# A one-core decoder layer: the first two u tiles split in an earlier stage, and a tile's products regrouped

## The chip, the core and the metric

The kernel runs on one core of a Trainium2 chip. The metric is the device time of one execution in microseconds; of several runs the median counts. Engines are named as in the profile: PE (TensorE), ACT (ScalarE), DVE (VectorE), POOL (GpSimd), SP (SyncE, which here only issues transfers). PEld is PE's weight load, which overlaps its products.

## The reference

One decoder layer over 512 tokens of width 1024: a mixer (gated delta net and sparse attention), an output projection, and a feed-forward with expert retrieval, in float32. What matters here is the beginning of that feed-forward. `h` is the normalised stream; its query `qy = h @ w_query` scores two sets of 128 keys for each of 8 heads, the best 16 x 16 pairs choose experts, and the chosen rows of two tables of 16384 rows, u and v, are used:

```python
qy = (xb @ w_query).reshape(n_tok, PEER_HEADS, 2, half)
s1 = jnp.einsum('nhd,hkd->nhk', qy[:, :, 0], sub_keys_1).astype(F32)
...
u = expert_u[eidx]
vv = expert_v[eidx]
act = jax.nn.gelu(jnp.einsum('nhkd,nd->nhk', u, xb).astype(F32), approximate=False)
return jnp.einsum('nhk,nhkd->nd', (gates * act).astype(vv.dtype), vv)
```

## The kernel before, in words

**Dense instead of gathered.** For the first 384 tokens the kernel multiplies all of u: 128 tiles of 128 experts x 1024, each with the 384 columns of h. The last 128 tokens ("own") gather their rows instead: POOL issues 128 indirect transfers (`gather`, issued from line 2083), DVE makes a dot product with each row (`take_dot`, line 1763).

**Split operands.** A product of float32 quality is made of three: every operand is split into a high part (a copy in the PE's reduced float32, by ACT) and a low part (what is left, a subtraction by DVE or POOL). A tile takes for each of its 8 chunks high x high, high x low and low x high (lines 1983 to 1985), 24 products of 384 columns, summed in one PSUM bank.

**The two stages.** Class `Tail` (line 379) is the end of the mixer's stage: 8 tiles of the output projection and 16 tiles of the query, `scalar` (line 424) and `vector` (line 458) being its programs on ACT and DVE. ACT splits weight tile i (`split`), DVE makes its low part (`w_rest`), PE multiplies, ACT stores the result (`store`); the last two stores stand at the end of ACT's program. SP's program ends with the loads of the keys and of the first four u tiles into `raw` (`first_tiles`, line 2121, issued at 547.5 to 549.9 us in the profile). Then all engines meet and the stage's semaphores are cleared.

`route_stage` (line 1487) follows. Each engine has a `step` for tile e, and `run` (line 1553) calls it in four parts: 64 tiles in which DVE chooses experts (phase 0, 4 bodies of 16), a bridge of 4, 48 tiles in which PE also places gates by one-hot products (phase 1, the second and third body in a hardware loop), and 12 at the end (phase 2). For tile e:

- ACT (line 1672) waits for the load and until PE has finished tile e - 2 (`first`), writes `u_hi[e % 2]`, counts `u_high`; then it applies gelu to tile e - 2 and counts `active`.
- The low part is made from `u_high` on: by POOL for tiles 0 to 67 (`low`, line 1727; from tile 17 on one gather stands behind each, and a gather waits for the dot four before it), by DVE for the rest (line 1758).
- PE (line 1957) first does the scores of a head if there are any (line 1968), waits for the low part (`low_wait`, line 1579) and for the bank (`active`), and makes the 24 products; the last counts `first`.
- SP (line 1589) loads tile e when the low part of tile e - 4 is made, and stores the gelu's output.

DVE in phase 0 is busy with the choice of experts for four groups of tokens, and with the dots of the rows gathered. The next stage, `value_layer` (line 1325), multiplies by v in the same manner and reuses `u_hi` and `u_lo` as its buffers.

The one order that the regrouping touches is PE's:

```python
low_wait(pe, phase, i, j)
...
for c in range(DC):
    mm(bank, u_hi[:, j % 2, cols], hi[:, c, 0:TD], start=c == 0, stop=False)
    mm(bank, u_hi[:, j % 2, cols], lo[:, c, 0:TD], start=False, stop=False)
    last = mm(bank, u_lo[:, j % 2, cols], hi[:, c, 0:TD], start=False, stop=c == DC - 1)
```

## Time and profile before

| | us |
|---|---|
| median of 3 runs | 1762.79 (1762.23 to 1765.77) |
| the profiled execution | 1763.67 |
| its span in the trace | 1761.9 |
| PE busy (share of the span) | 1666.0 (95%) |
| DVE busy | 1365.6 (78%) |
| ACT busy | 683.2 (39%) |
| POOL busy | 552.9 (31%) |

All durations of the trace belong to the profiled execution. The span is counted from its first instruction to its last; the execution's own time is 1.8 us longer. Products are pipelined, so their rows overlap: the spacing of their starts tells their price, and the modelled end of one reaches past the start of the next. In the trace the mixer's stage ends near 567 us, `route_stage` reaches to about 1205, the value layer to the end. "Idle before" in brackets is the time in which the engine had nothing running, and after the arrow stands what ended it.

### The profile page before, as it was taken

The page shows a single profiled execution, that of the slowest core. Times are in us where ns is not written, and L with a number is a line of the kernel's source. Part 1 is how long each engine was busy: PE and PEld are TensorE (multiplying, and loading weights), DVE is VectorE, ACT ScalarE, POOL GpSimd, SP SyncE. Part 2 cuts the span into 40 slices and gives each one's busy share as a digit, 9 for nine tenths or more (in the row PEclk, how much of TensorE's full clock was granted, in tenths as well). Part 3 has the DMA queues.
Part 4 walks back from the last instruction along what each step waited for, and adds up shares of the span by engine and source line. Part 5 has one row for each costly group of instructions (what it writes and reads, how often), then busy time and mean ns, then how long its engine had stood idle before and what let it go on. Part 6 is the DMA issues. An engine that isn't in the chain of part 4 may idle for free. (4 is left out here: it accounts for less than half of the span.)

```text
span 1761.9 us, 29202 instructions
## 1 busy us (share of the span) xinstructions
PE 1666.0 (95%) x10471; PEld 1516.2 (86%) x10471; DVE 1365.6 (78%) x2505; ACT 683.2 (39%) x1057; POOL 552.9 (31%) x393
## 2 busy tenths in 40 slices
PE   7998887968998999999999999999999999999997
PEld 4876675545777999999999999999999999999996
DVE  6743577777642589999899998957888888888885
ACT  5474223245332243443344444433333333333333
POOL 5000000004420467878723332323333233222220
PEclk9999997879999999999999999999999999999999
DMA  3321010001223468888779888889999999999992
GB/s 129 103 73 56 1 38 1 25 24 37 96 84 120 140 201 280 277 276 270 259 271 328 320 316 286 330 311 393 397 378 358 384 378 375 381 351 337 361 342 98
DMA packets 149145, 404.50 MB, mean 230 GB/s; under 512 B 14100, under 2 KB 71700, under 8 KB 145592
## 3 DMA queue, kind: packets, MB, share of 16 engines
q1 hardware_dynamic: 108728, 243.86, 40.9%
q0 software_dynamic: 36864, 134.23, 20.0%
q10 hardware_dynamic: 3456, 25.17, 3.6%
q8 instruction: 54, 0.88, 0.2%
q14 instruction: 43, 0.35, 0.1%
HBM read 350.77 MB, written 52.44 MB: 229 GB/s over the span
## 5 line engine op out<-in xcount | busy, mean ns | idle before, releaser
L1983 PE MATMUL bank<-hi_parts,rt_u_hi 128*128 128x384 f32 x1024 | 351.8, 344 | 10.2 <-POOL rt_u_lo L1729 9.4
L1468 PE MATMUL bank<-rt_w_hi,rt_u_hi 128*128 128x384 f32 x1024 | 342.4, 334 | 2.8 <-DVE rt_w_lo L1410 2.7
L1985 PE MATMUL bank<-hi_parts,rt_u_lo 128*128 128x384 f32 x1024 | 343.7, 336 | 0.0
L1984 PE MATMUL bank<-lo_parts,rt_u_hi 128*128 128x384 f32 x1024 | 343.7, 336 | 0.0
L1470 PE MATMUL bank<-rt_w_hi,rt_u_lo 128*128 128x384 f32 x1024 | 342.1, 334 | 0.0
L1469 PE MATMUL bank<-rt_w_lo,rt_u_hi 128*128 128x384 f32 x1024 | 342.1, 334 | 0.0
L1681 ACT ACTIVATE rt_u_hi<-raw 128x1024 fp32r<-128x1024 f32 x128 | 135.7, 1061 | 367.9 <-PE bank L1985 366.3
L1374 ACT ACTIVATE rt_u_hi<-raw 128x1024 fp32r<-128x1024 f32 x128 | 135.8, 1061 | 322.1 <-PE bank L1470 306.7
L2083 POOL DMA_INDIRECT h<-u_rows_dram,own_experts x128 | 170.1, 1329 | 252.5 <-DVE own_waste L1767 238.7
L2089 POOL DMA_INDIRECT qy<-v_dram,own_experts x128 | 131.3, 1026 | 356.9 <-DVE qy L1428 350.9
L1729 POOL TENSOR_TENSOR rt_u_lo<-raw,rt_u_hi 128x1024 fp32r<-128x1024 f32 x68 | 168.4, 2477 | 143.6 <-ACT rt_u_hi L1681 143.4
L1410 DVE TENSOR_TENSOR rt_u_lo<-raw,rt_u_hi 128x1024 fp32r<-128x1024 f32 x128 | 156.7, 1224 | 73.0 <-ACT rt_u_hi L1374 72.9
L1983 PEld LDWEIGHTS bank<-hi_parts,rt_u_hi 128*128 128x128 f32 x1024 | 193.5, 189 | 13.5 <-POOL rt_u_lo L1729 12.6
L1468 PEld LDWEIGHTS bank<-rt_w_hi,rt_u_hi 128*128 128x128 f32 x1024 | 192.2, 188 | 4.1 <-DVE rt_u_lo L1410 3.3
L1984 PEld LDWEIGHTS bank<-lo_parts,rt_u_hi 128*128 128x128 f32 x1024 | 193.7, 189 | 0.0
L1985 PEld LDWEIGHTS bank<-hi_parts,rt_u_lo 128*128 128x128 f32 x1024 | 193.3, 189 | 0.0
L1469 PEld LDWEIGHTS bank<-rt_w_lo,rt_u_hi 128*128 128x128 f32 x1024 | 192.2, 188 | 0.0
L1470 PEld LDWEIGHTS bank<-rt_w_hi,rt_u_lo 128*128 128x128 f32 x1024 | 192.2, 188 | 0.0
L1428 DVE SCALAR_TENSOR_TENSOR qy<-qy,own_weights 128x1024 f32<-128x1024 f32 x128 | 163.7, 1279 | 0.1
L1767 DVE SCALAR_TENSOR_TENSOR own_waste<-h,bank 128x1024 bf16<-128x1024 f32 x104 | 126.6, 1217 | 7.4 <-issue 3.6
L1760 DVE TENSOR_TENSOR rt_u_lo<-raw,rt_u_hi 128x1024 fp32r<-128x1024 f32 x60 | 73.4, 1223 | 32.1 <-ACT rt_u_hi L1681 27.1
L1894 DVE TENSOR_TENSOR qy<-qy,rt_piece 128x1024 bf16<-128x1024 bf16 x144 | 91.0, 687 | 5.2 <-DVE qy L1889 0.2
(345 smaller groups left out, 2696.5 us busy)
## 6 DMA issues: line engine op xcount, KB each, us to landing
raw<-u_dram SPq DMA_DIRECT2D x128, 512.0 KB, 4.1
raw<-v_dram SPq DMA_DIRECT2D x128, 512.0 KB, 7.0
active_scratch<-rt_act SPq DMA_DIRECT2D x128, 192.0 KB, 5.8
gates_scratch<-front ACTq DMA_DIRECT2D x12, 1024.0 KB, 7.3
gates_scratch<-back ACTq DMA_DIRECT2D x12, 1024.0 KB, 8.1
front<-gates_scratch SPq DMA_DIRECT2D x8, 1536.0 KB, 11.4
front<-active_scratch SPq DMA_DIRECT2D x64, 192.0 KB, 9.2
back<-active_scratch SPq DMA_DIRECT2D x64, 192.0 KB, 8.0
```

What stands on the lines that cost most here:

```text
L1374: nc.scalar.activation(v_hi[:, par, :], raw[:, j, :], ACT.Copy).then_inc(v_high, 1)
L1410: nc.vector.tensor_tensor(out, a, high.bitcast(F32), ALU.subtract).then_inc(done, 1)
L1428: nc.vector.scalar_tensor_tensor(own, ring[:, j, :], w_own[:, bass.ds(e, 1)], own, ALU.mult, ALU.add).then_inc(added, 1)
L1468: mm(bank, v_hi[:, j, cols], w_hi[:, j, :], start=start, stop=False)
L1469: mm(bank, v_hi[:, j, cols], w_lo[:, j, :], start=False, stop=False)
L1470: last = mm(bank, v_lo[:, j, cols], w_hi[:, j, :], start=False, stop=stop)
L1681: a(u_hi[:, j % 2, :], raw[:, j % 4, :], ACT.Copy).then_inc(u_high, 1)
L1729: nc.gpsimd.tensor_tensor(u_lo[:, e % 2, :], raw[:, e % 4, :], u_hi[:, e % 2, :].bitcast(F32), ALU.subtract).then_inc(u_low, 1)
L1983: mm(bank, u_hi[:, j % 2, cols], hi[:, c, 0:TD], start=c == 0, stop=False)
L1984: mm(bank, u_hi[:, j % 2, cols], lo[:, c, 0:TD], start=False, stop=False)
L1985: last = mm(bank, u_lo[:, j % 2, cols], hi[:, c, 0:TD], start=False, stop=c == DC - 1)
L2083: t.nc.gpsimd.indirect_dma_start(out=u_ring[:, k % RING, :], out_offset=None, in_=u_rows, in_offset=bass.IndirectOffsetOnAxis(ap=eidx[:, k ...
```

## The change

Two parts. First, ACT makes the high parts of u tiles 0 and 1 at the end of the tail, after the split of the query's last weight tile and the store of the query's tile 13, and ahead of the stores of its tiles 14 and 15; DVE makes the two low parts after its last `w_rest`. `route_stage` leaves both out on ACT and POOL. The buffers `u_hi` and `u_lo` lie, for this, where the first rows of `proj` are, which the mixer no longer uses by then; `u_high` and `u_low` are allocated outside the stages. Second, for every tile PE waits for `u_high`, makes the 16 products with `u_hi`, then waits for the low part and makes the 8 products with `u_lo`.

```diff
@@ class Tail
+        self.u, self.u_hi, self.u_lo, self.u_in = u, u_hi, u_lo, ahead["u"]
+        self.u_high, self.u_low = ahead["u_high"], ahead["u_low"]
@@ Tail.scalar
         for i in range(self.OUT + 6, self.N):
             self.split(act, i)
             store(i - 2 - self.OUT)
+        for e in range(2):
+            act.wait_ge(self.u_in[e], 16)
+            f(self.u_hi[:, e, :], self.u[:, e, :], ACT.Copy).then_inc(self.u_high, 1)
         for q in (2 * PH - 2, 2 * PH - 1):
             store(q)
@@ Tail.vector
         for i in range(self.OUT + 6, self.N):
             w_rest(i)
+        for e in range(2):
+            dve.wait_ge(self.u_high, e + 1)
+            tt(self.u_lo[:, e, :], self.u[:, e, :], self.u_hi[:, e, :].bitcast(F32), ALU.subtract).then_inc(self.u_low, 1)
@@ route_stage
-    u_high, u_low, u_low_late, first, active = (
-        t.sem("rt_" + k) for k in ("u_high", "u_low", "u_low_late", "first", "active"))
+    u_high, u_low = ahead["u_high"], ahead["u_low"]
+    u_low_late, first, active = (t.sem("rt_" + k) for k in ("u_low_late", "first", "active"))
...
-        u_hi, u_lo = sb("u_hi", [P, 2, D], F32R), sb("u_lo", [P, 2, D], F32R)
@@ route_stage, ACT's step
-                    act.wait_ge(ld_u[j % 4], 16 * (turn(phase, i, j) + 1))
                     fresh = head and phase == 0 and j < 2
                     if not fresh:
+                        act.wait_ge(ld_u[j % 4], 16 * (turn(phase, i, j) + 1))
                         act.wait_ge(first, e - 1)
-                    a(u_hi[:, j % 2, :], raw[:, j % 4, :], ACT.Copy).then_inc(u_high, 1)
-                    if not fresh:
+                        a(u_hi[:, j % 2, :], raw[:, j % 4, :], ACT.Copy).then_inc(u_high, 1)
                         old = not (head and phase == 0 and j < 6)
@@ route_stage, POOL
-                for e in range(BODY + 1):
+                for e in range(2, BODY + 1):
                     low(e)
@@ route_stage, PE's step
-                    low_wait(pe, phase, i, j)
+                    pe.wait_ge(u_high, e + 1)
                     if not (head and phase == 0 and j < 2):
                         pe.wait_ge(active, e - 1)
                     bank = t.bank[j % 2][:, 0:TD]
+                    chunk = [slice(c * P, (c + 1) * P) for c in range(DC)]
                     for c in range(DC):
-                        cols = slice(c * P, (c + 1) * P)
-                        mm(bank, u_hi[:, j % 2, cols], hi[:, c, 0:TD], start=c == 0, stop=False)
-                        mm(bank, u_hi[:, j % 2, cols], lo[:, c, 0:TD], start=False, stop=False)
-                        last = mm(bank, u_lo[:, j % 2, cols], hi[:, c, 0:TD], start=False, stop=c == DC - 1)
+                        mm(bank, u_hi[:, j % 2, chunk[c]], hi[:, c, 0:TD], start=c == 0, stop=False)
+                        mm(bank, u_hi[:, j % 2, chunk[c]], lo[:, c, 0:TD], start=False, stop=False)
+                    low_wait(pe, phase, i, j)
+                    for c in range(DC):
+                        last = mm(bank, u_lo[:, j % 2, chunk[c]], hi[:, c, 0:TD], start=False, stop=c == DC - 1)
                     last.then_inc(first, 1)
@@ build
+            place = nc.sbuf_base
             proj = inner.enter_context(nc.sbuf_tensor("proj", [P, NPROJ, PAD + T + 1], F32))
+            u_parts = nc.alloc_sbuf_tensor_at("rt_u_parts", [P, 4, D], F32R, offset=place)
+            u_hi, u_lo = u_parts[:, 0:2, :], u_parts[:, 2:4, :]
...
         with ExitStack() as peer:
+            peer.enter_context(nc.sbuf_tensor("u_parts_place", [P, 4, D], F32))
```

## Rows read from the trace of the kernel before

**Rows 1.** Waits of PE, 560 to 900 us: us in total, times, longest us.

```profile
PE bank L1983 <- POOL rt_u_lo L1729: 9.4, 7, 3.2
```

**Rows 2.** Timeline at the stage change: start, us, engine, line, operation; in brackets idle before.

```profile
566.77 0.39 PE L551 MATMUL bank<-hi_parts,conv_parts 128*128 128x512 f32 x1
...
569.41 0.89 PE L1968 MATMUL bank<-front,qy 128*128 128x128 f32 x4 [2.25 <-PEq L141]
572.93 0.69 PE L1983 MATMUL bank<-hi_parts,rt_u_hi 128*128 128x384 f32 x1 [2.62 <-POOL rt_u_lo L1729]
...
578.87 0.61 PE L1968 MATMUL bank<-front,qy 128*128 128x128 f32 x4
...
569.39 2.00 ACT L1681 ACTIVATE rt_u_hi<-raw 128x1024 fp32r<-128x1024 f32 x2 [1.59 <-PEq L141]
...
570.53 4.67 POOL L1729 TENSOR_TENSOR rt_u_lo<-raw,rt_u_hi 128x1024 fp32r<-128x1024 f32 x2 [71.55 <-ACT rt_u_hi L1681]
```

**Rows 3.** Windows at the stage change: busy per engine, then PEclk, DMA share, GB/s.

```profile
569.50:570.00 0.50, 0.50 (x4) 0.50 (x4) 0.23 (x2) 0.50 (x1) 0.00 (x0) 0.74 0.00 0
...
576.50:577.00 0.50, 0.50 (x4) 0.50 (x4) 0.00 (x0) 0.00 (x0) 0.00 (x0) 0.93 0.48 172
```

**Rows 4.** The query's end: ScalarE's timeline, and one window (columns as before).

```profile
556.99 0.58 ACT L434 ACTIVATE qy<-bank 128x512 f32<-128x512 f32 x1
561.59 0.60 ACT L434 ACTIVATE qy<-bank 128x512 f32<-128x512 f32 x1 [4.02 <-PE bank L551]
...
558.00:559.00 1.00, 1.00 (x6) 0.81 (x5) 0.34 (x1) 0.00 (x0) 0.00 (x0) 1.00 0.01 4
```

**Rows 5.** Timeline of one plain tile: its split, its low part, PE's first product.

```profile
616.41 1.06 ACT L1681 ACTIVATE rt_u_hi<-raw 128x1024 fp32r<-128x1024 f32 x1 [2.72 <-PE bank L1985]
...
617.55 2.40 POOL L1729 TENSOR_TENSOR rt_u_lo<-raw,rt_u_hi 128x1024 fp32r<-128x1024 f32 x1 [1.76 <-ACT rt_u_hi L1681]
...
620.32 0.33 PE L1983 MATMUL bank<-hi_parts,rt_u_hi 128*128 128x384 f32 x1
```

**Rows 6.** Timeline of PE: first products of tiles 11 and 15.

```profile
624.48 0.33 PE L1983 MATMUL bank<-hi_parts,rt_u_hi 128*128 128x384 f32 x1
...
642.35 0.45 PE L1983 MATMUL bank<-hi_parts,rt_u_hi 128*128 128x384 f32 x1 [0.56 <-POOL rt_u_lo L1729]
```

**Rows 7.** Timeline before tile 49: the gather, the low part, PE's first product.

```profile
792.11 1.69 POOL L2083 DMA_INDIRECT h<-u_rows_dram,own_experts  x1 [2.62 <-DVE own_waste L1767]
793.83 2.37 POOL L1729 TENSOR_TENSOR rt_u_lo<-raw,rt_u_hi 128x1024 fp32r<-128x1024 f32 x1
...
796.25 0.45 PE L1983 MATMUL bank<-hi_parts,rt_u_hi 128*128 128x384 f32 x1 [1.80 <-POOL rt_u_lo L1729]
```

**Rows 8.** Tile 65: PE's timeline, and a window (columns as before).

```profile
870.06 0.67 PE L1983 MATMUL bank<-hi_parts,rt_u_hi 128*128 128x384 f32 x1 [3.19 <-POOL rt_u_lo L1729]
...
873.50:874.00 0.50, 0.50 (x5) 0.50 (x4) 0.50 (x1) 0.00 (x0) 0.38 (x1) 0.97 1.05 401
```

**Rows 9.** Timeline of VectorE: its last idle before, and at, tile 68.

```profile
699.28 1.22 DVE L1767 SCALAR_TENSOR_TENSOR own_waste<-h,bank 128x1024 bf16<-128x1024 f32 x1 [1.03 <-issue]
...
881.41 1.23 DVE L1760 TENSOR_TENSOR rt_u_lo<-raw,rt_u_hi 128x1024 fp32r<-128x1024 f32 x1 [3.27 <-ACT rt_u_hi L1681]
```

**Rows 10.** Timeline at the loop's return: VectorE at tile 100, PE at tile 101.

```profile
1062.98 1.23 DVE L1760 TENSOR_TENSOR rt_u_lo<-raw,rt_u_hi 128x1024 fp32r<-128x1024 f32 x1 [4.26 <-issue]
...
1071.03 0.44 PE L1983 MATMUL bank<-hi_parts,rt_u_hi 128*128 128x384 f32 x1 [0.77 <-DVE rt_u_lo L1760]
```

**Rows 11.** Timeline of PE: a tile's edge in each of two loops.

```profile
1409.73 0.33 PE L1470 MATMUL bank<-rt_w_hi,rt_u_lo 128*128 128x384 f32 x1
1409.91 0.33 PE L1468 MATMUL bank<-rt_w_hi,rt_u_hi 128*128 128x384 f32 x1
...
1014.16 0.42 PE L1983 MATMUL bank<-hi_parts,rt_u_hi 128*128 128x384 f32 x1
1014.42 0.34 PE L1984 MATMUL bank<-lo_parts,rt_u_hi 128*128 128x384 f32 x1
```

More of the change, by code:

```diff
@@ L385, with __init__ @@
     OUT, LEAD, N = DC, 4, DC + 2 * PH
-    def __init__(self, t, x, mix, hi, lo, x_hi, x_lo, qy, raw, whi, wlo, inv, w_out, w_query):
+    def __init__(self, t, x, mix, hi, lo, x_hi, x_lo, qy, raw, whi, wlo, inv, w_out, w_query, u, u_hi, u_lo, ahead):
         self.t, self.x, self.mix, self.hi, self.lo, self.x_hi, self.x_lo = t, x, mix, hi, lo, x_hi, x_lo
@@ L1484, in value_layer, with route_stage @@
     return sync, split, follow, scalar, gpsimd, clear, vector, tensor
-def route_stage(t, qy, y, hi, lo, raw, front, back, u_d, gates_d, active_d, v_d, eidx, w_own, ahead):
+def route_stage(t, qy, y, hi, lo, raw, front, back, u_hi, u_lo, u_d, gates_d, active_d, v_d, eidx, w_own, ahead):
     nc = t.nc
@@ L2118, in build @@
         ahead = {"u": [nc.alloc_semaphore(name=f"rt_u_loaded{i}") for i in range(4)],
-                 "keys": nc.alloc_semaphore(name="rt_keys")}
+                 "keys": nc.alloc_semaphore(name="rt_keys"),
+                 "u_high": nc.alloc_semaphore(name="rt_u_high"), "u_low": nc.alloc_semaphore(name="rt_u_low")}
         def first_tiles(sp):
@@ L2131, in build @@
             w_parts = [conv_parts[:, k * H:(k + 1) * H, :].rearrange("p (s c) t -> p s (c t)", s=2) for k in (1, 2)]
-            tail = Tail(t, x, y, hi, lo, rough_hi, rough_lo, qy, weights, *w_parts, proj[:, 8, 0:T], a["w_out"], a["w_query"])
+            tail = Tail(t, x, y, hi, lo, rough_hi, rough_lo, qy, weights, *w_parts, proj[:, 8, 0:T], a["w_out"], a["w_query"],
+                        raw, u_hi, u_lo, ahead)
             mixer_stage(t, proj, conv, y, hi_rows, lo_rows, qy, raw_rows, front_rows, tail,
@@ L2144, in build @@
             ahead["act"] = [half[:, spread + j * TD:spread + (j + 1) * TD] for half in (front, back) for j in range(2)]
-            route_stage(t, qy, y, hi, lo, raw, front, back, a["u"], a["gates"], a["active"], a["v"], eidx, w_own, ahead)
+            route_stage(t, qy, y, hi, lo, raw, front, back, u_hi, u_lo, a["u"], a["gates"], a["active"], a["v"], eidx, w_own, ahead)
         final_stage(t, x, V_FIN, a["out"])
```

## The prediction

> **What bounds the kernel now.** I read four views, in this order. The page's first part gives TensorE (PE) 95% of the span, so the kernel is bound by PE and only PE's holes can pay. The waits of PE in the stretch the change touches (560 to 900 us, the first 68 of the 128 u tiles, whose low parts GpSimd makes) show seven waits for a low part, 9.4 us in all, the longest 3.2 [rows 1]. The timelines then say where they sit and who was late. At the stage change PE ends the query at about 567.0, is let through at 569.41, does one pair of scores and then waits 2.62 us, while ScalarE splits tiles 0 and 1 and GpSimd takes 4.67 us for their two low parts [rows 2]. The rest lies later: 0.56 before tile 15, 1.80 before tile 49, 3.19 before tile 65 [rows 6 to 8], and, by difference from 9.4, 1.2 in three more. Last, the granted clock: 0.74 in the half microsecond from 569.5, so falling there to the lower level, and 0.93 in the one from 576.5, so back [rows 3].
>
> A plain tile takes 624.48 - 620.32 = 4.16 us [rows 5, 6], 0.1735 per product. Its low part is ready only 1.06 us (ScalarE) and 2.40 us (GpSimd) after tile e-2 ends: 617.55 + 2.40 = 619.95, and tile e starts at 620.32 [rows 5]. So 0.37 us of slack, and any lengthening of GpSimd's operation, or any gather ahead of it in GpSimd's queue that waits for VectorE, stops PE.
>
> **Part one, the split of tiles 0 and 1 moved into the query.** ScalarE gets two splits of about 1 us, VectorE two subtractions of 1.23 us (the same operation as at tile 68 [rows 9]), GpSimd loses two of 2.3 [rows 2]. On ScalarE they stand behind the store that ends at 556.99 + 0.58 = 557.57 and ahead of the one that starts at 561.59, after 4.02 us of idle [rows 4]: 2.1 us fit. They wait for loads, and all DMA is over in the 558 window (0.01 busy) [rows 4]: even from 558.0 ScalarE is done by 560.2, VectorE by about 561.5. Behind the waiting ScalarE stand only the last two stores, behind VectorE nothing, and PE is on its own products till 567.0. Cost nothing; were the loads 2 us later, the store at 561.59 would slip, which no product waits for. SP's queue keeps its order, but its loads of tiles 4 and 5 no longer wait for tiles 0 and 1: nothing else is in flight there.
>
> Gain: PE goes from the scores (end 570.30) into tile 0 instead of at 572.93: 2.6 us. The clock: tile 0 now takes 578.87 - 572.93 = 5.94, that is 1.78 over 4.16, since it is at 1.2 GHz for 3.6 us. At tile 65 PE also came back from a hole to 1.2 GHz, and had 2.4 GHz again in the window at 873.5, 3.4 us after it resumed at 870.06 [rows 8]. If it has it as soon after 569.41, tile 0 runs slow from 570.3 to 572.9, and loses 1.3 instead of 1.8. Bounds: 2.6 less 0.5 (it stays low longer) to 2.6 + 1.8 (no fall); I take **2.9**, by the row at 870, the nearest.
>
> **Part two, high products first.** PE now needs the low part 16 x 0.1735 = 2.8 us after a tile's start, so the slack grows from 0.37 to 3.1 us. The bank, the number of products and the weight loads stay. Added: one more wait on a semaphore per tile, in front of the ninth last product. No row has a wait between two products of one tile; the nearest have them between tiles. Across a tile's edge in the value layer, with two waits on counters in a loop, the spacing is 0.18 as inside; after the one-hot products the first product takes 0.26 instead of 0.17 [rows 11]. So 0 to 0.09 per tile; I take 0, the edge of the same kind of products.
>
> Which holes close? Up to 645 all of them: (642.35 - 624.48) - 4 x 4.16 = 1.2 us in tiles 11 to 14 [rows 6]. So everything that follows runs 2.9 + 1.2 = 4.1 us earlier, VectorE too: till 699.28 its dots wait for gathers [rows 9], which GpSimd issues behind the low parts, hence at PE's pace. From there to 878 VectorE has no idle row. It is then its own clock, 4.1 us early, and GpSimd's gathers, each waiting for a dot, hang on it. Before tile 49 the gather waited 2.62 us for VectorE and the low part came behind it, done at 796.20; PE began at 796.25 [rows 7]. With the change that low part is done 4.1 us earlier and PE may have its 2.8 us of high products behind it: PE can be **4.1 + 2.8 = 6.9** us early there, no more. The waits till there (1.2 in three small ones, 1.80) would give about 7.1, so the cap just holds. At tile 65 the same repeats: the hole of 3.19 does not vanish, it moves into the middle of the tile, because PE, now 6.9 us early, waits for a gather that is 4.1 early. I expect a wait of some 4 us there in front of the low products, the clock low after it as now, and still 6.9 us.
>
> What is late next: VectorE at tile 68, where it begins to make the low parts. It waits 3.27 us for ScalarE there now [rows 9], so it is free at 878.14, or 874.0 with its 4.1; ScalarE's split is then ready at 881.41 - 6.9 = 874.5. It just holds. One more hole: at the loop's return VectorE stands 4.26 us with nothing to wait for, and PE loses 0.77 at tile 101 for the low part [rows 10]; with 2.8 us more that closes: **0.9** with what the modelled product end covers. Nothing after that changes.
>
> Sum: 6.9 + 0.9 = 7.8 us. The profiled execution took 1763.67 (span 1761.9), 0.9 above the median of 1762.79; the three runs reach from 1762.23 to 1765.77. 1762.8 - 7.8 = **1755.0**.
>
> **Rivals.** (a) VectorE swallows it. If its dots don't follow the gathers before 699, or its own operations lengthen beside GpSimd's shifted ones, it comes to tile 68 unshifted, and PE's lead is worth the 3.27 us that VectorE had to spare there, plus 0.9: 4.2 us, 1758.6; with less to spare, 3 us, 1759.8. For it: VectorE is without idle for 180 us. Against it: its wait at 699.28 is on a transfer. (b) The clock is not lost. PE's idle ahead of the scores is only 2.25 us [rows 2]; with no second hole the fall at 569.5 may not come (4.4 at the start instead of 2.9), nor the one at tile 65 if PE's lead is smaller (1.7 us, half speed for 3.4 us): 11.0 us, 1751.8. Against it: the 0.74 row was measured with only the 2.25 us hole behind it [rows 3]. The Trainium skill (TensorE: Matmul & The Clock Gate, section "Why this matters for your kernels") warns of idle gaps longer than the 2.25 us left here; by that page the clock would stay up at the start and the time be 1753.5. The row speaks against it, so I keep the fall. (c) Slower: the wait inside the tile stops the next weights from being loaded ahead. Price 0.09 in each of 128 tiles [rows 11], 11.5 us, less 7.8: 1766.5. It decides from 0.06 us per tile on. Against it: a satisfied wait at a tile's edge costs nothing in the same rows. (d) The moved split doesn't do what it says, because the tail's end or the stage's entry is later by as much: then 1.2 + 2.8 + 0.9 = 4.9, 1757.9.
>
> **Numbers.** Forecast 0.55, (a) 0.17, (b) 0.15, (d) 0.08, (c) 0.05. A measurement of this kernel tells 0.2% (3.5 us) from no change, so faster means below 1759.3. The forecast, (b), (d) and two thirds of (a) lie there: 0.55 + 0.15 + 0.08 + 0.11 = 0.89, less some for a sum of small holes: 0.84. Same takes the rest of (a), 0.12; slower 0.04. The range runs from (b) to (a)'s worse end, 1751.8 to 1759.8.
>
> **What would show it.** Tile 0's first product at about 570.3 right behind the scores; 0.9 clock by 573; no wait of PE for a low part before tile 49; one inside tile 65 of about 4 us, in front of its low products; VectorE's wait at tile 68 shrunk to under 1 us; no idle at tile 101; the spacing between high and low products 0.17 to 0.18. Wrong if that spacing is 0.25, if PE waits for one-hot operands of VectorE in tiles 68 to 72, or if the first product still starts past 572.

## The result, and the profile after

The changed kernel takes 1749.68 us (median of 12 runs, 1745.99 to 1755.17). The kernel before, measured beside it, takes 1759.15 (12 runs, 1753.53 to 1765.77), not the 1762.79 of the three runs that the prediction started from. The ratio is 0.9943, 95% interval 0.9926 to 0.996: 10.0 us of 1759, between 7.0 and 13.0. The profiled execution took 1751.43, with a span of 1749.7.

**A ruler first.** The two profiled executions part before the change does anything: the scores that open the second stage start at 569.41 before [rows 2] and at 564.48 after. The moved split stands ahead of these scores, in the tail; but the tail is as long in both. From PE's first product with a low weight part in it (first row before, second after) to the scores it is 569.41 - 407.64 = 161.8 us before and 564.48 - 402.71 = 161.8 after, so the 4.9 us lie ahead of the tail.

```profile
407.64 0.40 PE L551 MATMUL bank<-hi_parts,conv_parts 128*128 128x512 f32 x1
```

```profile
402.71 0.40 PE L560 MATMUL bank<-hi_parts,conv_parts 128*128 128x512 f32 x1
```

All that follows is measured from the scores. S is the time from them to the end of the span: 1761.9 - 569.41 = 1192.5 before, 1749.7 - 564.48 = 1185.2 after, a drop of 7.3 us.

The waits of PE after, 560 to 900 us (us in total, times, longest us), for [rows 1]:

```profile
PE bank L1994 <- POOL rt_u_parts L1736: 2.7, 2, 2.6
...
PE bank L1975 <- DVE rt_work L1790: 1.3, 1, 1.3
PE bank L2014 <- ACT rt_gate L1678: 1.2, 1, 1.2
PE bank L2014 <- DVE qy L1901: 0.7, 1, 0.7
```

Waits for GpSimd's low parts fell from 9.4 us in seven to 2.7 in two, and stand now in front of the low products (line 1994), inside a tile. Two waits for VectorE are new (1.3 and 0.7). The 1.2 us for ScalarE's gates are not: before has the same wait at 906.81, outside this window.

The timeline of after at the stage change, with the tail's two new steps, for [rows 2, 4]:

```profile
552.52 2.00 ACT L459 ACTIVATE rt_u_parts<-raw 128x1024 fp32r<-128x1024 f32 x2
...
556.64 0.60 ACT L437 ACTIVATE qy<-bank 128x512 f32<-128x512 f32 x1 [2.12 <-PE bank L560]
...
553.61 2.36 DVE L503 TENSOR_TENSOR rt_u_parts<-raw,rt_u_parts 128x1024 fp32r<-128x1024 f32 x2 [0.21 <-ACT rt_u_parts L459]
...
564.48 0.89 PE L1975 MATMUL bank<-front,qy 128*128 128x128 f32 x4 [2.25 <-PEq L141]
565.02 0.67 PE L1990 MATMUL bank<-hi_parts,rt_u_parts 128*128 128x384 f32 x1
...
569.20 0.33 PE L1991 MATMUL bank<-lo_parts,rt_u_parts 128*128 128x384 f32 x1
569.37 1.55 PE L1994 MATMUL bank<-hi_parts,rt_u_parts 128*128 128x384 f32 x8
```

The moved split costs the tail nothing: ScalarE's share is done at 554.52, and its next store still waits 2.12 us for PE. Tile 0 starts 0.54 us after the scores (before: 572.93 - 569.41 = 3.52). From its last high product to its first low one PE spaces 569.37 - 569.20 = 0.17 us, as between any two products: the added wait is free when it is satisfied. The clock fell and came back as forecast (windows of after; columns as in [rows 3]):

```profile
565.00:565.50 0.50, 0.50 (x4) 0.50 (x4) 0.02 (x1) 0.00 (x0) 0.00 (x0) 0.50 0.61 74
...
568.50:569.00 0.50, 0.50 (x4) 0.50 (x3) 0.00 (x0) 0.00 (x0) 0.00 (x0) 1.00 0.28 107
```

Tiles 49 and 52 in after, POOL and PE, for [rows 7]:

```profile
781.75 1.70 POOL L2092 DMA_INDIRECT h<-u_rows_dram,own_experts  x1 [3.75 <-DVE own_waste L1774]
783.47 2.40 POOL L1736 TENSOR_TENSOR rt_u_parts<-raw,rt_u_parts 128x1024 fp32r<-128x1024 f32 x1
...
785.92 1.66 PE L1994 MATMUL bank<-hi_parts,rt_u_parts 128*128 128x384 f32 x8 [0.16 <-POOL rt_u_parts L1736]
...
798.07 0.71 PE L1975 MATMUL bank<-front 128*128 128x128 f32 x4 [1.27 <-DVE rt_work L1790]
```

And tile 65 with what follows, for [rows 8, 9]:

```profile
855.79 1.69 POOL L2092 DMA_INDIRECT h<-u_rows_dram,own_experts  x1 [5.81 <-DVE own_waste L1774]
857.51 2.36 POOL L1736 TENSOR_TENSOR rt_u_parts<-raw,rt_u_parts 128x1024 fp32r<-128x1024 f32 x1
...
859.92 1.66 PE L1994 MATMUL bank<-hi_parts,rt_u_parts 128*128 128x384 f32 x8 [2.58 <-POOL rt_u_parts L1736]
...
870.38 1.22 DVE L1767 TENSOR_TENSOR rt_u_parts<-raw,rt_u_parts 128x1024 fp32r<-128x1024 f32 x1
...
874.81 1.50 PE L2014 MATMUL bank<-qy 128*128 128x128 bf16 x24 [0.73 <-DVE qy L1901]
```

Windows of after in the same stretch:

```profile
858.00:861.00 3.00, 1.08 (x6) 1.08 (x7) 2.93 (x5) 0.00 (x0) 2.84 (x2) 1.00 0.60 175
...
849.00:876.00 27.00, 23.69 (x151) 23.06 (x150) 26.55 (x33) 10.60 (x14) 14.70 (x8) 1.00 0.71 228
```

The wait of tile 65 moved into the tile, 2.58 us; GpSimd's low part stands behind a gather that waited 5.81 us for VectorE. VectorE is busy 26.55 of 27 us here. At 870.38 it begins the low part of tile 68, without idle time before it, and behind that PE waits for VectorE's one-hot operands.

The last place is the value layer. PE's waits there for VectorE's low part (`rt_w_lo`) grew from 2.7 us in two to 4.1 in three. VectorE stands without a wait at its loop's turn, 3.22 us after and 1.80 before, and in after PE waits for it right behind (first two rows after, the last one before):

```profile
1225.29 0.56 DVE L1447 TENSOR_TENSOR rt_w<-front,back 128x384 f32<-128x384 f32 x1 [3.22 <-issue]
...
1227.60 0.41 PE L1477 MATMUL bank<-rt_w_hi,rt_u_parts 128*128 128x384 f32 x1 [1.28 <-DVE rt_w_lo L1419]
```

```profile
1237.60 0.56 DVE L1438 TENSOR_TENSOR rt_w<-front,back 128x384 f32<-128x384 f32 x1 [1.80 <-issue]
```

### The profile page after: what moved, and what is told of

Same layout as the page of the kernel before. It is cut to its first block and busy times, and to the rows that moved or that the text cites. A ratio compares the mean times of both kernels' runs of the same rounds, so it can differ in the third digit from the quotient of the medians.

```text
span 1749.7 us, 29234 instructions
## 1 busy us (share of the span) xinstructions
PE 1658.3 (95%) x10471; PEld 1510.9 (86%) x10471; DVE 1369.7 (78%) x2507; ACT 682.9 (39%) x1057; POOL 547.8 (31%) x391
## 5 line engine op out<-in xcount | busy, mean ns | idle before, releaser
L1990 PE MATMUL bank<-hi_parts,rt_u_parts 128*128 128x384 f32 x1024 | 350.4, 342 | 0.0
L1477 PE MATMUL bank<-rt_w_hi,rt_u_parts 128*128 128x384 f32 x1024 | 342.4, 334 | 4.2 <-DVE rt_w_lo L1419 4.1
L1991 PE MATMUL bank<-lo_parts,rt_u_parts 128*128 128x384 f32 x1024 | 343.2, 335 | 0.0
L1479 PE MATMUL bank<-rt_w_hi,rt_u_parts 128*128 128x384 f32 x1024 | 342.1, 334 | 0.0
L1478 PE MATMUL bank<-rt_w_lo,rt_u_parts 128*128 128x384 f32 x1024 | 342.1, 334 | 0.0
L1689 ACT ACTIVATE rt_u_parts<-raw 128x1024 fp32r<-128x1024 f32 x126 | 133.7, 1061 | 360.6 <-PE bank L1994 338.4
L1383 ACT ACTIVATE rt_u_parts<-raw 128x1024 fp32r<-128x1024 f32 x128 | 135.8, 1061 | 322.7 <-PE bank L1479 308.2
L1419 DVE TENSOR_TENSOR rt_u_parts<-raw,rt_u_parts 128x1024 fp32r<-128x1024 f32 x128 | 156.7, 1224 | 74.7 <-ACT rt_u_parts L1383 65.2
L1994 PE MATMUL bank<-hi_parts,rt_u_parts 128*128 128x384 f32 x1024 | 198.5, 334 | 2.7 <-POOL rt_u_parts L1736 2.7
L1477 PEld LDWEIGHTS bank<-rt_w_hi,rt_u_parts 128*128 128x128 f32 x1024 | 192.2, 188 | 5.6 <-DVE rt_u_parts L1419 5.0
L1991 PEld LDWEIGHTS bank<-lo_parts,rt_u_parts 128*128 128x128 f32 x1024 | 193.3, 189 | 0.0
L1990 PEld LDWEIGHTS bank<-hi_parts,rt_u_parts 128*128 128x128 f32 x1024 | 193.3, 189 | 0.0
L1478 PEld LDWEIGHTS bank<-rt_w_lo,rt_u_parts 128*128 128x128 f32 x1024 | 192.3, 188 | 0.0
L1479 PEld LDWEIGHTS bank<-rt_w_hi,rt_u_parts 128*128 128x128 f32 x1024 | 192.3, 188 | 0.0
L1994 PEld LDWEIGHTS bank<-hi_parts,rt_u_parts 128*128 128x128 f32 x1024 | 179.2, 188 | 3.4 <-POOL rt_u_parts L1736 3.4
L1767 DVE TENSOR_TENSOR rt_u_parts<-raw,rt_u_parts 128x1024 fp32r<-128x1024 f32 x60 | 73.3, 1222 | 28.9 <-ACT rt_u_parts L1689 28.9
```

What stands on the lines that cost most here:

```text
L1383: nc.scalar.activation(v_hi[:, par, :], raw[:, j, :], ACT.Copy).then_inc(v_high, 1)
L1419: nc.vector.tensor_tensor(out, a, high.bitcast(F32), ALU.subtract).then_inc(done, 1)
L1477: mm(bank, v_hi[:, j, cols], w_hi[:, j, :], start=start, stop=False)
L1478: mm(bank, v_hi[:, j, cols], w_lo[:, j, :], start=False, stop=False)
L1479: last = mm(bank, v_lo[:, j, cols], w_hi[:, j, :], start=False, stop=stop)
L1689: a(u_hi[:, j % 2, :], raw[:, j % 4, :], ACT.Copy).then_inc(u_high, 1)
```

## The experiments

One table for all profiled executions, read from PE's timeline and the span. The first column is when the scores start; tiles 1, 73 and 127 are their first products, counted from there; the value layer is the span less tile 127's start.

| kernel | scores | tile 1 | tile 73 | tile 127 | value layer | S | span |
|---|---|---|---|---|---|---|---|
| before | 569.4 | 9.8 | 344.3 | 631.2 | 561.3 | 1192.5 | 1761.9 |
| before, again | 558.6 | 9.7 | 343.9 | 630.8 | 559.9 | 1190.7 | 1749.3 |
| after | 564.5 | 6.6 | 335.9 | 622.4 | 562.8 | 1185.2 | 1749.7 |
| after, again | 564.3 | 6.6 | 335.3 | 621.3 | 561.3 | 1182.7 | 1746.9 |
| split ahead alone | 561.3 | 6.6 | 343.7 | 631.5 | 559.8 | 1191.3 | 1752.6 |
| order alone | 564.8 | 6.9 | 335.3 | 621.1 | 562.0 | 1183.1 | 1747.9 |
| order alone, again | 563.3 | 7.1 | 336.3 | 622.1 | 562.7 | 1184.8 | 1748.1 |
| after, short dots | 563.8 | 6.6 | 329.9 | 616.6 | 563.6 | 1180.2 | 1744.0 |
| after, short low parts | 563.3 | 6.6 | 329.9 | 616.4 | 561.6 | 1178.0 | 1741.3 |
| before, short low parts | 568.9 | 10.0 | 333.3 | 619.9 | 562.6 | 1182.5 | 1751.4 |
| after, scores later | 561.3 | 6.6 | 338.3 | 625.0 | 562.4 | 1187.4 | 1748.7 |
| after, longer bridge | 564.9 | 6.6 | 328.3 | 622.1 | 565.7 | 1187.9 | 1752.8 |
| after, both of these | 563.1 | 6.6 | 334.0 | 628.1 | 565.3 | 1193.4 | 1756.5 |
| after, gathers later | 561.3 | 6.6 | 335.4 | 622.0 | 561.0 | 1183.1 | 1744.4 |
| order alone, gathers later | 563.5 | 6.9 | 335.7 | 621.5 | 564.2 | 1185.7 | 1749.2 |
| after, gathers and scores later | 565.3 | 6.6 | 335.2 | 621.7 | 565.4 | 1187.1 | 1752.4 |
| before, gathers later | 563.9 | 9.7 | 342.8 | 629.3 | 561.0 | 1190.4 | 1754.3 |

(With the longer bridge, tiles 68 to 71 have no one-hot products and four later tiles have them instead, so its tile 73 doesn't compare.)

**The two halves.** Theory: VectorE's pace caps what PE gains; rival: the halves add up as the prediction's terms do. Part one alone keeps the old order of products:

```diff
-                    pe.wait_ge(u_high, e + 1)
+                    low_wait(pe, phase, i, j)
...
-                    low_wait(pe, phase, i, j)
...
+                        mm(bank, u_hi[:, j % 2, cols], hi[:, c, 0:TD], start=c == 0, stop=False)
+                        mm(bank, u_hi[:, j % 2, cols], lo[:, c, 0:TD], start=False, stop=False)
+                        last = mm(bank, u_lo[:, j % 2, cols], hi[:, c, 0:TD], start=False, stop=c == DC - 1)
```

> The changed kernel with a tile's products in the old order, so part one alone. I count S, from the second stage's first scores to the end of the span: 1761.9 - 569.41 = 1192.5 us before, 1749.7 - 564.48 = 1185.2 changed. My theory (PE's holes close until VectorE sets the pace; what came before the stage change is scatter of the clock): only the start is won, 3.2 us, and VectorE and GpSimd shift with PE, so the holes before tiles 15, 49 and 65 stay, some 6.7 us of waits for GpSimd's low part. S 1188.8 to 1190.0, ratio to the kernel before about 0.998. Rival (the two parts simply add, and the rest of the measured 10 us is a real gain ahead of the stage change that comes with part one): ratio 0.996 or lower, and the first scores 3 us or more earlier than before in the timed runs' clocks too.

Measured: 1759.07 (12 runs) against 1760.3, ratio 0.9988 (0.9973 to 1.0003); S 1191.3. It gets its 3.2 us at the start (tile 1 at 6.6 for 9.8) and has none left at tile 127 (631.5 against 631.2 and 630.8). PE's timeline and the window behind it show where most of it went:

```profile
860.76 0.69 PE L1990 MATMUL bank<-hi_parts,rt_u_parts 128*128 128x384 f32 x1 [4.92 <-POOL rt_u_parts L1736]
```

The window:

```profile
860.00:863.00 3.00, 2.24 (x7) 2.24 (x8) 2.90 (x4) 0.00 (x0) 2.82 (x3) 0.50 0.65 202
```

The wait before tile 65 grew from 3.19 [rows 8] to 4.92, with a clock at the lower level behind it.

Part two alone is the diff's lines on PE's step, put into the kernel before, and nothing else; ScalarE and GpSimd split tiles 0 and 1 in the second stage as before.

> The kernel before with the products regrouped, so part two alone. My theory: the start is won almost whole without part one, since tile 0's high products can begin about 1.1 us after the stage's entry, when ScalarE has split the tile, and GpSimd's low part is made under them; some 1 us of the 7.3 is missing. S 1185.5 to 1187.0, ratio about 0.9965. Rival (the parts add): S about 1188.4 (7.3 less the 3.2 of the start), ratio 0.9977.

Measured: 1749.69 (6 runs), ratio 0.9946 (0.9925 to 0.9966), the changed kernel's own time. Tile 1 starts 6.9 us after the scores, against 9.8 before and 6.6 with both parts: at the start PE needs only ScalarE's high parts, and the two low parts come while it makes the 16 high products.

```profile
564.81 0.90 PE L1968 MATMUL bank<-front,qy 128*128 128x128 f32 x4 [2.25 <-PEq L141]
565.90 0.69 PE L1983 MATMUL bank<-hi_parts,rt_u_hi 128*128 128x384 f32 x1 [0.19 <-ACT rt_u_hi L1681]
```

Both parts close the same hole, so the second closes nothing. With S 2.1 below that of both parts, the moved split even seemed to cost something; the second executions below take that back.

**Who holds the low parts.** Two kernels leave work out of the changed one, to free VectorE or GpSimd:

```diff
-                    take_dot(k, k % RING, 16 * (k // RING + 1))
+                    r, part = k % RING, slice(0, 64)
...
+                    d.scalar_tensor_tensor(waste[:, part], ring[:, r, part], 1.0, h_tok[:, part], ALU.mult, ALU.mult,
+                                           accum_out=dots[:, k:k + 1]).then_inc(dot, 1)
```

> The changed kernel with VectorE's 48 dot products of the first 64 tiles made over 64 of the 1024 columns (their values are then not the reference's): some 50 us less work for VectorE there, the transfers all the same. My theory (VectorE's pace limits the gain from tile 49 on): PE's waits at tiles 49, 52, 65 and 69 go, together 4.2 us of the ledger, S 1180.0 to 1181.5. Rival (GpSimd's own operations or the transfers limit it): the waits of PE for GpSimd's low part stay over 2 us and S within 1 us of 1185.2.

Measured: S 1180.2. A dot of 64 columns takes 221 ns instead of 1220, and no wait of PE for a low part, for the scores' banks or for one-hot operands is left: tile 73 starts at 329.9 instead of 335.9. GpSimd's subtractions and the transfers are all still there, so it was VectorE's time that held PE.

```diff
-                    nc.gpsimd.tensor_tensor(u_lo[:, e % 2, :], raw[:, e % 4, :], u_hi[:, e % 2, :].bitcast(F32),
+                    part = slice(0, P)
+                    nc.gpsimd.tensor_tensor(u_lo[:, e % 2, part], raw[:, e % 4, part], u_hi[:, e % 2, part].bitcast(F32),
```

> The changed kernel with GpSimd's low part made for 128 of the 1024 columns of tiles 2 to 67 (the rest of u_lo is left as it was, so the result is not the reference's). My theory: VectorE lost its lead because its two-input operations run longer beside GpSimd's subtraction: its four halvings of 128x512 went from 452 ns each before to 2220 ns. With GpSimd's operation short they fall under 700 ns, VectorE gets 5 us or more back by tile 65, and PE's waits from tile 49 to 69 shrink by at least half: S 1181 to 1183. Rival (they are longer for another reason, such as a transfer or their place in the code): they stay above 1500 ns, and S within 1 us of 1185.2.

Measured: S 1178.0, lower than expected; tile 73 at 329.9 too. VectorE's halvings (each adds the second half of its rows to the first; here the groups of its lines by form, 560 to 880 us: busy us, mean ns; before, after, after with short low parts) tell why GpSimd's work costs VectorE time:

```profile
L1818 DVE TENSOR_TENSOR back<-back 128x2048 bf16<-128x2048 bf16 x4 | 7.9, 1979 | 0.0
L1818 DVE TENSOR_TENSOR back<-back 128x1024 bf16<-128x1024 bf16 x8 | 7.7, 965 | 0.3
...
L1818 DVE TENSOR_TENSOR back<-back 128x512 bf16<-128x512 bf16 x4 | 1.8, 452 | 0.1
```

```profile
L1825 DVE TENSOR_TENSOR back<-back 128x1024 bf16<-128x1024 bf16 x8 | 10.0, 1250 | 0.3
...
L1825 DVE TENSOR_TENSOR back<-back 128x512 bf16<-128x512 bf16 x4 | 8.9, 2220 | 0.1
...
L1825 DVE TENSOR_TENSOR back<-back 128x2048 bf16<-128x2048 bf16 x4 | 7.9, 1978 | 0.0
```

```profile
L1826 DVE TENSOR_TENSOR back<-back 128x2048 bf16<-128x2048 bf16 x4 | 4.9, 1221 | 0.0
...
L1826 DVE TENSOR_TENSOR back<-back 128x512 bf16<-128x512 bf16 x4 | 1.9, 473 | 0.1
```

The mean of 2220 mixes one addition of 0.47 us with three of 2.8, the short time and GpSimd's own 2.4 together. One of the three (timeline of after, VectorE and GpSimd):

```profile
791.61 2.82 DVE L1825 TENSOR_TENSOR back<-back 128x512 bf16<-128x512 bf16 x1
...
791.70 2.39 POOL L1736 TENSOR_TENSOR rt_u_parts<-raw,rt_u_parts 128x1024 fp32r<-128x1024 f32 x1
```

The change moved these meetings onto the small halvings: 26.8 us in the three rows of after against 17.4 before. The Trainium skill (SBUF — State Buffer, section "Who interferes with whom") says that a VectorE operation with both inputs in SBUF contends with a GpSimd operation that reads SBUF, that the lock is exclusive, and that the order of issue decides which of the two is blocked. The length of the wait agrees. The order can't be told from the starts that the trace shows: in before, GpSimd again starts 0.09 us behind VectorE (802.04 and 801.95), and there VectorE takes 0.46 and GpSimd 2.64.

The same in the kernel before, from the third tile on:

```diff
-                    nc.gpsimd.tensor_tensor(u_lo[:, e % 2, :], raw[:, e % 4, :], u_hi[:, e % 2, :].bitcast(F32),
+                    part = slice(0, D if e < 2 else P)
+                    nc.gpsimd.tensor_tensor(u_lo[:, e % 2, part], raw[:, e % 4, part], u_hi[:, e % 2, part].bitcast(F32),
```

> The kernel before, with GpSimd's low parts from the third tile on made for 128 of the 1024 columns only; what is left out: the other 896 columns of these tiles' low parts, so the products with them are of stale data, while every matmul, load and gather stays. S is the time from the first scores matmul of the second stage to the end of the span (before 1192.5, after 1185.2). Theory: all that the new order of products is worth beyond the first tile is the GpSimd subtraction that it hides, so with short subtractions the old order loses nothing either: no wait of TensorE for GpSimd's low parts behind tile 1, the clock whole at tile 65, and S = 1192.5 less 3.0 (tiles 12 to 46), 2.4 (48 and 49), 3.9 (65 with its clock) and 1.0 (101) = 1182.2, between 1181 and 1184. The 128x2048 halvings of VectorE fall below 1400 ns from 1979, since they too lie beside GpSimd's subtraction in the kernel before. Rival: the order is worth something of its own (weights, spacing), and S stays above 1186.

Measured: S 1182.5, by the sum 1182.2; the 128x2048 halvings 1221 ns. From tile 1 to tile 127 it takes 619.9 - 10.0 = 609.9 us, the changed kernel with the same edit 616.4 - 6.6 = 609.8. So the order of products has no worth of its own: beyond the start it is worth the GpSimd operations that it hides.

**Moving the waits about.** First the wait at tile 52:

```diff
-                    if phase == 0 and j < PH:
-                        h = j
+                    late = phase == 0 and i >= 2
+                    if phase == 0 and (j < 4 or 4 + late <= j < PH + late):
+                        h = j if j < 4 else j - late
```

> The changed kernel, with the scores of the last four heads placed one tile later in the loop's bodies from the third on, so that tile 52 does not wait for VectorE's top-two of the route. The wait of 1.3 us at tile 52 (1.55 us with what follows it) goes in every theory. Theory: TensorE's wait inside tile 65 is set by GpSimd, which waits for VectorE's dot products, and VectorE goes by its own clock there; then the 1.55 us come back as a longer wait inside tile 65 (2.6 grows to about 4.1) and S stays at 1184.7 to 1185.6. Rival: VectorE follows TensorE's scores, moves with them, and S falls by the whole of it, to 1183.4 to 1184.0.

Measured: S 1187.4, slower than either theory. The wait at tile 52 went, the one inside tile 65 grew to 5.21 (timeline of POOL and PE, then a window):

```profile
854.83 1.69 POOL L2093 DMA_INDIRECT h<-u_rows_dram,own_experts  x1 [6.68 <-DVE own_waste L1774]
...
858.96 2.93 PE L1995 MATMUL bank<-hi_parts,rt_u_parts 128*128 128x384 f32 x8 [5.21 <-POOL rt_u_parts L1736]
```

The window:

```profile
858.00:861.00 3.00, 2.04 (x6) 2.05 (x7) 2.90 (x4) 0.00 (x0) 2.82 (x3) 0.57 0.54 169
```

The gather is let go 854.83 - 561.27 = 293.6 us after the scores, in after 291.3. The theory had VectorE at its own clock; it was fed its scores later and became 2.3 us later itself.

```diff
-    BRIDGE = 4
+    BRIDGE = 8
...
-                    gather(e - BODY)
-                for k in range(START[1] - BODY, EARLY_DOTS + RING):
+                    if e < NB * BODY + RING:
+                        gather(e - BODY)
+                for k in range((NB - 1) * BODY + RING, EARLY_DOTS + RING):
```

> The changed kernel, with GpSimd making the low parts of four more tiles at the start of the one-hot phase (eight in place of four), so that VectorE is freed of four subtractions of 1.23 us there. Theory: TensorE's waits at tiles 69 and 71 (1.1 us together) and its loss at tile 101 against the order-only kernel (0.75 us) are VectorE's lateness in that phase; they go, and S is 1183.2 to 1184.3, if the waits of the value layer do not grow by it. Rival: the value layer's waits for VectorE's low parts take it back (they are behind VectorE's own idle at the turn of the phase), and S stays at 1184.8 to 1185.5.

Measured: S 1187.9, a miss: tile 127 is where it was (622.1), and the value layer is longest of all (565.7), with a wait of PE that the profile puts down to nothing and a clock that is low behind it (timeline, then windows):

```profile
859.56 2.93 PE L1995 MATMUL bank<-hi_parts,rt_u_parts 128*128 128x384 f32 x8 [2.57 <-POOL rt_u_parts L1736]
...
1194.30 0.66 PE L1477 MATMUL bank<-rt_w_hi,rt_u_parts 128*128 128x384 f32 x1 [2.90 <-issue]
```

```profile
858.00:861.00 3.00, 1.44 (x4) 1.44 (x5) 2.93 (x5) 0.00 (x0) 2.83 (x3) 0.69 0.64 182
...
1196.00:1199.00 3.00, 3.00 (x11) 3.00 (x11) 1.50 (x2) 1.99 (x4) 0.00 (x0) 0.50 1.02 415
```

Both diffs together:

> Both edits together: later scores and eight bridge tiles. Theory: the second edit pays, the first only moves its wait to tile 65, and S is 1183.0 to 1184.3, a ratio of about 0.9935 to the kernel before. Rival: both pay in full, S is 1181.5 to 1182.5 (0.992). Third: neither, 1185.2 (0.994).

Measured: ratio 0.9979 (0.9966 to 0.9993; 12 runs), S 1193.4: worse than each alone, and none of the three theories.

Then the gather ahead of the low part of tile 65, moved behind it:

```diff
                     low(e)
-                    gather(e - BODY)
-                for k in range(START[1] - BODY, EARLY_DOTS + RING):
+                    if e > BODY + 1:
+                        gather(e - BODY - 1)
+                for k in range(START[1] - BODY - 1, EARLY_DOTS + RING):
```

> The changed kernel, with GpSimd issuing each gather of the expert's rows one low part later, so that the low part of tile 65 no longer stands behind a gather that waits 5.8 us for VectorE's dot products. Theory: that place in GpSimd's order is the whole cause of the wait of 2.6 us inside tile 65 (and of the 0.4 us lost at tile 49); both go, nothing takes them back, and S (first scores matmul of the second stage to the end of the span; before 1192.5, after 1185.2) is 1181.7 to 1182.6. Rival one: VectorE's dot products now wait for their rows, VectorE falls behind and tiles 52, 69 and 71 wait longer for it: S 1184 to 1186. Rival two, from the experiment with later scores: whatever TensorE gains ahead of tile 65 comes back there or behind it with more than its own size: S above 1186.

Measured: ratio 0.9949 (0.9931 to 0.9967; 6 runs), no better than the change. S 1183.1 lies between the theory and the first rival, and its timeline holds both:

```profile
858.72 1.66 PE L1995 MATMUL bank<-hi_parts,rt_u_parts 128*128 128x384 f32 x8 [0.64 <-POOL rt_u_parts L1736]
...
868.05 1.67 PE L1995 MATMUL bank<-hi_parts,rt_u_parts 128*128 128x384 f32 x8 [0.74 <-DVE rt_u_parts L1768]
...
871.21 1.50 PE L2015 MATMUL bank<-qy 128*128 128x128 bf16 x24 [1.49 <-DVE qy L1902]
```

Tile 65 no longer waits, as the theory said; tiles 66 and 68 and the one-hot products ahead of tile 69 wait instead, the last two for VectorE, and tile 73 starts at 335.4 as before the edit.

The same diff on the order alone:

> The order of products alone (no split ahead of the stage), with the gathers one low part later. Theory: the same 2.85 us as in the changed kernel, from the order-only kernel's 1183.1: S 1180.0 to 1180.8, and the split ahead is still worth nothing on top. Rival: the order-only kernel's lead over the changed kernel was chance at the turns of VectorE's loops (its idle there differs by over 1 us from kernel to kernel with no edit near it), and S is 1181.5 to 1183, no better than the changed kernel with the same edit.

Measured: ratio 0.9953 (0.9935 to 0.9971; 6 runs), tile 73 at 335.7, tile 127 at 621.5, and a value layer of 564.2: S 1185.7, neither theory nor rival.

With the scores' diff in addition, on the changed kernel:

> The changed kernel with the gathers one low part later and the scores of the last four heads one tile later, the edit that alone made the wait inside tile 65 grow to 5.2 us. Theory: that growth was again the low part behind the waiting gather, so with both edits the wait at tile 52 goes and does not come back: S 1180.0 to 1181.3. Rival: VectorE gets its scores later and is later itself, and tiles 68 to 72 wait for it: S 1182.5 to 1186.

Measured: tile 73 at 335.2, tile 127 at 621.7, S 1187.1: the rival's side and beyond its range, and again by the value layer (565.4).

The gathers' diff alone, on the kernel before:

> The kernel before, with the gathers one low part later. Theory: the two long waits of the kernel before (1.8 us at tile 49, 3.2 us at tile 65 with 1.2 us of low clock behind it) were low parts behind waiting gathers, and go without any change in the order of products: S = 1192.5 less 2.1 and 4.5, 1185.5 to 1186.5, as good as the change. The short waits of about half a microsecond at tiles 14, 18, 30, 34 and 46 stay. Rival: GpSimd is late there anyway, because its subtraction comes behind ScalarE's high part, and S stays above 1189.

Measured: S 1190.4, the rival's side. Tile 49's hole went as the theory said (the short waits, which the trace of before has at tiles 15, 30, 43 and 59, not where the theory put them, mostly stayed); the one of tile 65 came a tile later:

```profile
867.22 0.44 PE L1984 MATMUL bank<-hi_parts,rt_u_hi 128*128 128x384 f32 x1 [2.24 <-POOL rt_u_lo L1729]
```

Seven executions, of the changed kernel, of its order alone and of their versions with later gathers, put tile 73 at 335.2 to 336.3, whichever of the waits ahead of it they remove. Only the three kernels in which VectorE or GpSimd does less come below, at 329.9 to 333.3 (the longer bridge aside). In these seven VectorE begins the low part of tile 68 at 305.1 to 306.3 after the scores (870.38 - 564.48 = 305.9 in the execution shown). So VectorE sets tile 73, and PE's holes ahead of it are only places where the same lateness shows.

**The same kernels a second time.** What was open: whether the 10.0 us measured, against 7.3 in the traces, is a larger effect or a different level.

> The kernel before, unchanged, in a second profiled execution. Theory: the second stage repeats itself, so S is 1192.0 to 1193.0 again (1192.5), TensorE waits for GpSimd's low parts 9.4 us in seven waits again, and what differs from run to run lies ahead of it: the first scores begin anywhere from 561 to 569. Rival: S itself scatters by 2 us or more, and then one pair of profiles cannot size the change.

Measured: S 1190.7, 1.3 under the theory's 1192.0 and just short of the rival's 2; the waits for GpSimd 9.0 us in six. The scores start at 558.6, 10.8 us sooner than in the first execution, with the same instructions ahead of them.

> The changed kernel, unchanged, in a second profiled execution. Theory: S is 1184.7 to 1185.7 again (1185.2), with the wait inside tile 65 of 2.6 us and TensorE's clock whole behind it. Rival: S scatters; in particular the clock falls behind the wait inside tile 65, as it did behind the same wait in the kernel with the longer bridge, and S is 1186.4 or more.

Measured: S 1182.7, under the theory by 2, though the clock did fall behind the wait of tile 65, as the rival had it:

```profile
858.89 2.93 PE L1994 MATMUL bank<-hi_parts,rt_u_parts 128*128 128x384 f32 x8 [2.57 <-POOL rt_u_parts L1736]
```

The window:

```profile
858.00:861.00 3.00, 2.11 (x7) 2.11 (x8) 2.90 (x4) 0.00 (x0) 2.82 (x3) 0.57 0.60 167
```

Tile 73 is none the later for it (335.3): PE loses time to the clock at tile 65, and in exchange does not wait for VectorE's one-hot operands behind it.

> The order of products alone, in a second profiled execution. Theory: S is 1182.6 to 1183.6 again (1183.1), so the split made ahead does cost 2 us in the second stage when the order is changed as well. Rival: its lead was chance at the turns of VectorE's loops, and S is 1184.2 to 1186.

Measured: S 1184.8: the rival. The two pairs give 1191.6 before, 1183.9 after, 1183.9 for the order alone. The change is worth 1191.6 - 1183.9 = 7.7 us, all of it the order's, and S scatters by some 2 us, so differences of that size between other single executions in the table say nothing. What repeats better is tile 127: 631.2 and 630.8 before, 622.4 and 621.3 after, 9.1 us on the mean, of which the value layer gives back 1.5 (560.6 to 562.1 on the mean).

## Why the prediction was wrong

**The level was the step that failed.** "1762.8 - 7.8 = 1755.0" took the median of three runs for the level from which the change would be counted. Beside the changed kernel twelve runs of the kernel before have it at 1759.15, 3.6 us lower, and that is most of the 5.3 us by which 1755.0 misses 1749.68. The other 1.7 are the drop: 7.8 against 9.5 between the two medians. Counted from 1759.15, the same terms give 1751.4, and the same range, 1748.2 to 1756.2, holds the result. Nor is 1759.15 a fixed level: measured beside the experiments, the unchanged kernel has medians of 1760.3, 1762.66 and 1759.96, over 17, 17 and 11 runs. The three runs reached over 3.5 us, the twelve over 12; the range left no room for the level.

The drop itself, 7.8, is what the two pairs of traces show (7.7), and lies inside the measured 7.0 to 13.0. How it is made up is another matter: below, several terms fail in opposite directions.

What moves the level lies ahead of the change. The windows at 109 us show one place, before and before again:

```profile
109.00:112.00 3.00, 3.00 (x8) 2.30 (x7) 0.93 (x1) 2.97 (x5) 0.00 (x0) 0.50 0.00 0
```

```profile
109.00:112.00 3.00, 3.00 (x14) 2.26 (x13) 0.28 (x1) 2.99 (x4) 0.00 (x0) 1.00 0.00 0
```

PE is busy in both; at 1.2 GHz it gets through 8 products instead of 14. Added up ahead of the scores, the time at the lower clock is 68.3 us in the first execution of before and 44.4 in the second. Half of the difference, 12 us, is near the 10.8 by which their scores differ. For small differences this does not hold: the two executions of after have 58.0 and 61.4 us, and their scores are only 0.2 apart, the second the earlier. What makes the clock fall in one execution and not in the other was not tried.

**The start (2.9): right in size, 3.2 measured, wrong in its cause.** The prediction gave it to part one, and rival (d) priced a useless part one at 4.9 us in all. Part two alone buys 2.9 of the 3.2 and the whole 7.7. What (d) supposed did not happen: the tail is as long as before. The step missed that with high products first the low parts of tiles 0 and 1 get their 2.8 us too.

**Tiles 11 to 14 (1.2): right**, 1.4 measured from tile 1 to tile 16. **The free wait: right**, spacing 0.17; rival (c) is out.

**The cap of 6.9: right in form, mis-sized.** VectorE was to be "its own clock, 4.1 us early". The low part of tile 49 was done at 783.47 + 2.40 - 564.48 = 221.4 after the scores, before at 793.83 + 2.37 - 569.41 = 226.8 [rows 7]: 5.4 earlier. With the 2.8 us of high products this is the 8.2 by which tile 50 started earlier, not 6.9. Nor is the lead fixed. At tile 65 PE was let go at 859.92 - 564.48 = 295.4, before at 870.06 - 569.41 = 300.7 [rows 8]: 5.3 earlier. VectorE was free for tile 68 at 305.9, before at 878.14 - 569.41 = 308.7 [rows 9]: only 2.8 earlier. VectorE's operations change their length with what GpSimd does beside them (the halvings above), and it follows PE's scores. The sum up to the cap was off as well: of the "three small ones" that it puts ahead of tile 49, one (0.44 us, at 841.61) stands before tile 59.

**Tile 65: right in place.** The wait moved to the front of the low products, 2.6 us where "some 4" was expected; the clock kept its upper level in this execution and fell in the next.

**Tile 68, "it just holds": failed one step on.** PE waits for no low part there. But VectorE, 2.8 us early and not 4.1, is late with the one-hot operands behind it (0.73), which was named beforehand as a sign of error, and PE waits for it at tile 52 as well (1.27). Of 9.6 us gained at tile 66 (306.5 against 296.9 after the scores) 8.4 are left at tile 73; in the second pair, whose tile 66 was delayed by the clock, 8.8 and 8.6. That is rival (a)'s mechanism, VectorE taking part of it back, at a fraction of its price.

**Tile 101 (0.9): 0.4 in the first pair, 0.8 in the second. "Nothing after that changes": failed.** In the value layer 1.5 us are given back on the mean; 1.28 and 1.49 of it are PE's wait behind VectorE's loop turn in the two executions of after, where the two of before have none and 0.25. With the cap too low and the end too high, the errors cancelled in the sum: that 7.8 meets 7.7 is in part luck.

Rival (b) had the clock whole at the start: the window at 565.00 (0.50) refutes it, as the 0.74 of [rows 3] had. By the page cited there (the Trainium skill, TensorE: Matmul & The Clock Gate, "Why this matters for your kernels") the clock would have stayed up; the measurement decides against it here.

## What to carry to other kernels

Before an absolute time is forecast, ask how far runs of the same kernel lie apart and where; a ruler that starts behind the scatter, with a stretch ahead of it that is equally long in both kernels, took 10.8 us out of this comparison. Where two edits are made together, ask of each hole whether the other edit closes it already. When an engine is busy 26.55 of 27 us, a hole of another engine that is removed ahead of it comes back behind it: price the removal by when the busy engine is done, not by the hole.

## What the runs showed of the hardware that was not expected

The same wait of 2.57 to 2.58 us in the same place, inside tile 65, was followed by the full clock in three executions (after 2.58, the order alone 2.57 and 2.58) and by the lower one in two (0.57 in the second execution of after, 0.69 with the longer bridge): the length of PE's idle alone does not tell.

VectorE's idle without a wait at the same loop's turn in the value layer goes on to PE: where it is over 2.1 us, PE waits right behind it for the idle less 1.9 us (1.28 behind 3.22, 1.49 behind 3.43, 2.55 behind 4.45). It is 3.06 to 4.45 us in eleven of the twelve executions with the new order, and 1.80 to 2.19 in three of the five with the old, with no edit at that place; the two kernels with short low parts have it the other way round, 2.11 with the new order and 3.54 with the old. What sets it was not tried, and it is only a part of the value layer's scatter of 559.8 to 565.7 us.
